# Decoder layer on eight cores: loads, weight order and first tiles of the value stage rearranged

## What was changed

- `xload` holds four token tiles in place of two, the first four are asked for at once, and each later one when the scaling of the tile four before it is done. The rotation tables, which lie in the enlarged area, are asked for after tile 15 is scaled.
- Weight blocks 0 and 1 are asked for at the start, blocks 2 and 3 once tile 3 has landed.
- The norm weights, the group-norm weights and the convolution weights come through ScalarE's queue into `Sf`; ScalarE copies their transposes out of PSUM after the first tile's root, and VectorE waits for them ahead of its first multiplication by the norm weight.
- VectorE scales all 17 tiles of the stage. Its order is scale n, norm-weight multiplication n, scale n+1.
- The first four tiles do their first 8 matmuls (weight block 0) tile after tile, each behind its own transposes; their last 8 (weight block 1) follow together.
- There are three groups of units, of 6, 6 and 5 tiles, with `V_NORM` and the new `V_AHEAD` (where ScalarE works on a tile's norm) to match.

The declaration of the two further semaphores is left out of the diff.

```diff
@@ -28,9 +28,10 @@
 RMS_EPS = 1e-6
 GN_EPS = 1e-5
 NSLOT = 4
-V_GROUPS = ((0, 4), (4, 8), (8, 12), (12, 17))
+V_GROUPS = ((0, 6), (6, 12), (12, 17))
 V_UNITS = [(n, cb) for a, b in V_GROUPS for cb in range(2) for n in range(a, b)]
-V_NORM = [n if n < 4 else min(2 * n - 3, V_UNITS.index((n, 0)) - 1) for n in range(17)]
+V_NORM = [n if n < 6 else min(2 * n - 5, V_UNITS.index((n, 0)) - 1) for n in range(17)]
+V_AHEAD = [0 if n < 5 else 1 if n == 5 else V_NORM[n] - 2 for n in range(17)]
 TB = [(0, 512), (512, 512), (1024, 128)]
 TBP = [(0, 512), (512, 512)]
 LG = [math.log(1.0 - 2.0 ** (-5.0 - h)) for h in range(H)]
@@ -192,7 +193,7 @@
 
 
     k.vtok = rx(0, 17 * 1024, BF16).rearrange("p (t c) -> p t c", t=17)
-    k.xload = rx(8704, 2 * D).rearrange("p (a d) -> p a d", a=2)
+    k.xload = rx(8704, 4 * D).rearrange("p (a d) -> p a d", a=4)
     k.kT = rx(8704, 8 * T, BF16).rearrange("p (h t) -> p h t", h=8)
     k.rot = rx(13312, 2 * T).rearrange("p (a t) -> p a t", a=2)
     k.rotp = rx(15616, 2 * TP).rearrange("p (a t) -> p a t", a=2)
@@ -228,7 +229,7 @@
     k.mvst = k.Sf[:, 0:4, :].rearrange("p h e -> p (h e)")
 
     oof = k.oo[:, :, :].rearrange("p a t -> p (a t)")
-    k.gst = oof[:, 0:128]
+    k.gst = k.Sf[:, 0, :]
     k.xn2 = oof.bitcast(BF16)[:, 0:2 * D].rearrange("p (a d) -> p a d", a=2)
     k.t1m, k.t1p = oof[:, 0:T], oof[:, T:T + TP]
     k.rsq, k.t1q = oof[:, 0:640], oof[:, 640:1280]
@@ -368,7 +369,7 @@
 
 def pe_norm(k, pe, n):
     S = k.S
-    pe.wait_ge(*(S["a_xn"] if n % 2 == 0 else S["v_xn"]).at(n))
+    pe.wait_ge(*(S["a_xn"] if n % 2 == 0 and n > 16 else S["v_xn"]).at(n))
     if n > 26:
         pe.wait_ge(*S["v_nev"].at(n - 1))
     elif n >= 2:
@@ -394,11 +395,37 @@
     return ins
 
 
+def pe_v_unit(k, pe, idx, half):
+
+    S, W = k.S, k.W
+    n, cb = V_UNITS[idx]
+    if idx >= 4:
+        pe.wait_ge(*S["a_v"].at(*V_UNITS[idx - 4]))
+    src, t0 = (k.hprevT, 128 * n) if n < 8 else (k.hT, 128 * (n - 8))
+    for kc in range(KC) if half is None else range(8 * half, 8 * half + 8):
+        ins = pe.matmul(psf(k, idx % 4), src[:, kc, t0:t0 + 128], W.tile(k.wv[cb][kc // 8])[:, kc % 8, :], start=kc == 0, stop=kc == KC - 1)
+    if half != 0:
+        ins.then_inc(*S["p_v"].tick(n, cb))
+
+
 def pe_v(k, pe):
 
     S, W = k.S, k.W
-    nn = 0
+    for n in range(4):
+        pe_norm(k, pe, n)
+        if n == 0:
+            pe.wait_ge(*W.landed(k.wv[0][0]))
+        pe.wait_ge(*S["v_nev"].at(n))
+        pe_v_unit(k, pe, n, 0)
+    pe.wait_ge(*W.landed(k.wv[0][1]))
+    for n in range(4):
+        if n == 2:
+            pe_norm(k, pe, 4)
+        pe_v_unit(k, pe, n, 1)
+    nn = 5
     for idx, (n, cb) in enumerate(V_UNITS):
+        if idx < 4:
+            continue
         while nn < 17 and V_NORM[nn] <= idx:
             pe_norm(k, pe, nn)
             nn += 1
@@ -406,12 +433,7 @@
             pe.wait_ge(*W.landed(j))
         if cb == 0:
             pe.wait_ge(*S["v_nev"].at(n))
-        if idx >= 4:
-            pe.wait_ge(*S["a_v"].at(*V_UNITS[idx - 4]))
-        src, t0 = (k.hprevT, 128 * n) if n < 8 else (k.hT, 128 * (n - 8))
-        for kc in range(KC):
-            ins = pe.matmul(psf(k, idx % 4), src[:, kc, t0:t0 + 128], W.tile(k.wv[cb][kc // 8])[:, kc % 8, :], start=kc == 0, stop=kc == KC - 1)
-        ins.then_inc(*S["p_v"].tick(n, cb))
+        pe_v_unit(k, pe, idx, None)
         for j in k.wv[cb]:
             k.used[j] = ("p_v", (n, cb))
 
@@ -1053,7 +1075,7 @@
     act.activation(out=k.xn2[:, j, :], in_=xt, func=AF.Square, accum_out=k.stat[:, so:so + 1]).then_inc(*S["a_ss"].tick(n))
     act.wait_ge(*S["a_ss"].at(n))
     act.activation(out=k.stat[:, so + 1:so + 2], in_=k.stat[:, so:so + 1], func=AF.Sqrt, bias=RMS_EPS, scale=1.0 / D).then_inc(*S["a_ms"].tick(n))
-    if j == 0:
+    if j == 0 and n > 16:
         act.wait_ge(*S["v_rs"].at(n))
         act.activation(out=k.xn2[:, j, :], in_=xt, func=AF.Copy, scale=k.stat[:, so + 2:so + 3]).then_inc(*S["a_xn"].tick(n))
 
@@ -1082,9 +1104,11 @@
     S = k.S
     nn = 0
     for idx, (n, cb) in enumerate(V_UNITS):
-        while nn < 17 and V_NORM[nn] - 2 <= idx:
-            act.wait_ge(*S["d_x%d" % (nn % 2)].at(nn))
-            act_norm(k, act, nn, k.xload[:, nn % 2, :])
+        while nn < 17 and V_AHEAD[nn] <= idx:
+            act.wait_ge(*S["d_x%d" % (nn % 4)].at(nn))
+            act_norm(k, act, nn, k.xload[:, nn % 4, :])
+            if nn == 0:
+                act_setup(k, act)
             nn += 1
         act.wait_ge(*S["p_v"].at(n, cb))
         act.activation(out=k.vtok[:, n, 512 * cb:512 * cb + 512], in_=psf(k, idx % 4), func=AF.Copy).then_inc(*S["a_v"].tick(n, cb))
@@ -1399,12 +1423,20 @@
         act.activation(out=k.stat[:, 1:2], in_=k.stat[:, 0:1], func=AF.Sqrt, bias=RMS_EPS, scale=1.0 / D).then_inc(*S["a_fms"].tick(t))
 
 
-def act_program(k, act):
+def act_setup(k, act):
     S = k.S
     act.wait_ge(*S["p_setup"].at("g"))
     act.activation(out=k.gT[:, :, :].rearrange("p a k -> p (a k)"), in_=psf(k, 0, 64), func=AF.Copy)
     act.activation(out=k.gnT[:], in_=psf(k, 0, 8, 64), func=AF.Copy)
     act.activation(out=k.cwT[:, :, :].rearrange("p k c -> p (k c)"), in_=psf(k, 0, 24, 72), func=AF.Copy).then_inc(*S["a_setup"].tick("g"))
+
+
+def act_program(k, act):
+    S = k.S
+    for i, g in enumerate((k.ln_mix_g, k.ln_mem_g, k.ln_xa_g, k.ln_ffn_g)):
+        act.dma_start(out=k.gst[16 * i:16 * i + 16, :], in_=g.rearrange("(kc p) -> kc p", p=128)).then_inc(*S["d_setup"].tick("g", i))
+    act.dma_start(out=k.gst[64:72, :], in_=k.ret_gn_g.rearrange("(kc p) -> kc p", p=128)).then_inc(*S["d_setup"].tick("gn"))
+    act.dma_start(out=k.gst[72:96, :], in_=k.conv_w.rearrange("k (kc p) -> (k kc) p", p=128)).then_inc(*S["d_setup"].tick("conv"))
     act_v(k, act)
     act_k(k, act)
     act_heads(k, act)
@@ -1424,7 +1456,7 @@
     j, so = n % 2, 4 * (n % 2)
     dve.wait_ge(*S["a_ms"].at(n))
     dve.reciprocal(out=k.stat[:, so + 2:so + 3], in_=k.stat[:, so + 1:so + 2]).then_inc(*S["v_rs"].tick(n))
-    if j == 1:
+    if j == 1 or n < 17:
         dve.wait_ge(*S["v_rs"].at(n))
         dve.tensor_scalar(out=k.xn2[:, j, :], in0=xt, scalar1=k.stat[:, so + 2:so + 3], scalar2=None, op0=ALU.mult).then_inc(*S["v_xn"].tick(n))
 
@@ -1460,17 +1492,11 @@
 
 def dve_v(k, dve):
     S = k.S
-    ns = no = 0
-    for idx in range(len(V_UNITS)):
-        while ns < 17 and V_NORM[ns] - 2 <= idx:
-            dve_norm_scale(k, dve, ns, k.xload[:, ns % 2, :])
-            if no < 17 and V_NORM[no] <= idx and ns > no:
-                dve_v_out(k, dve, no)
-                no += 1
-            ns += 1
-        while no < 17 and V_NORM[no] <= idx:
-            dve_v_out(k, dve, no)
-            no += 1
+    for n in range(17):
+        dve_norm_scale(k, dve, n, k.xload[:, n % 4, :])
+        if n == 0:
+            dve.wait_ge(*S["a_setup"].at("g"))
+        dve_v_out(k, dve, n)
 
 
 def dve_v_out(k, dve, n):
@@ -1851,7 +1877,6 @@
 
 def dve_program(k, dve):
     S = k.S
-    dve.wait_ge(*S["a_setup"].at("g"))
     dve_v(k, dve)
     dve_k(k, dve)
     dve_heads(k, dve)
@@ -1886,7 +1911,9 @@
         src = k.ck if i < 8 else k.cv
         pool.dma_start(out=k.ring[:, n % 4, :], in_=src[hd, i % 8]).then_inc(*S["d_c%d" % (n % 4)].tick(n))
 
-    weights(0, k.wxo[0][0])
+    weights(0, 2)
+    pool.wait_ge(*S["d_x3"].at(3))
+    weights(2, k.wxo[0][0])
     pool.wait_ge(*S["p_op"].at(0, 3, NT - 1))
     for n in range(4):
         cache(n)
@@ -1913,24 +1940,22 @@
 
     def x_tile(n):
         src = k.xprev[128 * n:128 * n + 128, :] if n < 8 else srcs[n - 8]
-        sp.dma_start(out=k.xload[:, n % 2, :], in_=src).then_inc(*S["d_x%d" % (n % 2)].tick(n))
+        sp.dma_start(out=k.xload[:, n % 4, :], in_=src).then_inc(*S["d_x%d" % (n % 4)].tick(n))
 
     x_tile(0)
     sp.dma_start(out=k.identf[:], in_=k.c_ident).then_inc(*S["d_setup"].tick("ident"))
-    for i, g in enumerate((k.ln_mix_g, k.ln_mem_g, k.ln_xa_g, k.ln_ffn_g)):
-        sp.dma_start(out=k.gst[16 * i:16 * i + 16, :], in_=g.rearrange("(kc p) -> kc p", p=128)).then_inc(*S["d_setup"].tick("g", i))
-    sp.dma_start(out=k.gst[64:72, :], in_=k.ret_gn_g.rearrange("(kc p) -> kc p", p=128)).then_inc(*S["d_setup"].tick("gn"))
-    sp.dma_start(out=k.gst[72:96, :], in_=k.conv_w.rearrange("k (kc p) -> (k kc) p", p=128)).then_inc(*S["d_setup"].tick("conv"))
-    x_tile(1)
-    for n in range(2, 17):
-        sp.wait_ge(*(S["a_xn"] if n % 2 == 0 else S["v_xn"]).at(n - 2))
+    for n in range(1, 4):
         x_tile(n)
-        if n == 4:
+    for n in range(4, 17):
+        sp.wait_ge(*S["v_xn"].at(n - 4))
+        x_tile(n)
+        if n == 8:
             sp.dma_start(out=k.cst[:], in_=k.c_cst).then_inc(*S["d_cst"].tick("cst"))
             sp.dma_start(out=k.m4[:], in_=k.c_m4).then_inc(*S["d_m4"].tick("m4"))
             sp.dma_start(out=k.mask, in_=k.c_mask).then_inc(*S["d_mask"].tick("mask"))
-            sp.dma_start(out=k.rotp, in_=k.c_rotp).then_inc(*S["d_rotp"].tick("prev"))
```

(6 more changed lines are left out.)

## The program it belongs to

```python
def rmsnorm(x, g):
    xf = x.astype(jnp.float32)
    y = xf * lax.rsqrt(jnp.mean(xf * xf, axis=-1, keepdims=True) + RMS_EPS)
    return (y * g.astype(jnp.float32)).astype(x.dtype)
...
def mixer_sublayer(x, pos, s0, conv_buf, ln_g, w_in, conv_w, gn_g, w_out):
    B, T, _ = x.shape
    h = rmsnorm(x, ln_g)
    z = h @ w_in
    R, C = RET_WIDTH, CONV_WIDTH
    q, k, v, g, bg, cg, hin = jnp.split(
        z, [R, 2 * R, 3 * R, 4 * R, 4 * R + C, 4 * R + 2 * C], axis=-1)
    q = rotary(q.astype(jnp.float32).reshape(B, T, RET_HEADS, RET_DIM), pos)
    k = rotary(k.astype(jnp.float32).reshape(B, T, RET_HEADS, RET_DIM), pos) * (RET_DIM ** -0.5)
    v = v.astype(jnp.float32).reshape(B, T, RET_HEADS, RET_DIM)
    o, s_new = retention(q, k, v, s0.astype(jnp.float32))
```

## Where the time went without the edit

| what | value |
|---|---|
| time, median of 2 runs | 2534.29 us (2506.31 to 2562.27) |
| the profiled execution's own time | 2418.06 us |
| its span, slowest of 8 cores | 2416.2 us (others from 2401.0) |
| mean granted TensorE clock, core 7 | 0.966 |
| TensorE matmul busy | 2225.2 us, 92% of the span |
| VectorE busy | 867.0 us, 36% |
| ScalarE busy | 504.8 us, 21% |
| unit matmuls of the value stage (L413) | 63.6 us in the page's group of tiles 0 to 7, 65.1 us in that of tiles 8 to 16, with waits of 24.0 and 3.6 us in front of them |

### Its profile

How to read it: one execution, slowest core, us unless ns; L and a number is a source line. 1 busy time by engine, 2 the same in 40 slices (tenths; PEclk the granted TensorE clock), 3 DMA queues, 4 the chain that set the end, 5 groups by cost and what they waited for, 6 DMA issues and landing times.

```text
span 2416.2 us, 33417 instructions; the slowest of 8 cores (2401.0 to 2416.2 us)
## 1 busy us (share of the span) xinstructions
PE 2225.2 (92%) x13265; PEld 1131.5 (47%) x13265; DVE 867.0 (36%) x1309; ACT 504.8 (21%) x962; POOL 107.2 (4%) x203
## 2 busy tenths in 40 slices
PE   2999997777999987999999899999999999999988
PEld 1444554444555433554454454544544445445443
DVE  1333674443322110524537304143242241340416
ACT  2442355554000000531234200000000000000002
POOL 0000000000000000011111000000000000000000
PEclk9999998888999988999999999999999999999999
DMA  8324133334856765579898334334344443333333
GB/s 208 114 88 88 35 80 106 105 101 111 179 93 109 166 107 104 94 126 153 157 176 147 55 68 71 55 68 77 64 70 70 70 70 61 66 66 67 61 82 157
DMA packets 44842, 238.33 MB, mean 99 GB/s; under 512 B 5300, under 2 KB 8084, under 8 KB 22932
## 3 DMA queue, kind: packets, MB, share of 16 engines
q0 software_dynamic: 28656, 174.11, 41.6%
q1 hardware_dynamic: 16036, 62.09, 7.5%
HBM read 389.69 MB, written 20.59 MB: 170 GB/s over the span
## 4 chain that ended last, share of the span: by engine, by line
PE 82%; DMA 6%; ACT 5%; DVE 3%; issue 3%; SPq 0%; DVEq 0%; POOL 0%; ACTq 0%; POOLq 0%
PE PS L346 41%; PE PS L1026 12%; PE PS L797 5%; PE PS L413 5%; PE PS L715 4%; PE PS L393 3%; PE PS L776 3%; PE PS L999 3%; DMA SL<-w_mix_out 2%; DMA RA<-cv 1%; PE PS L356 1%; PE PS L632 1%; ACT oo L1180 1%; ACT oo L1053 1%; ACT RA L1166 1%
## 5 line engine op out<-in xcount | busy, mean ns | idle before, releaser
L346 PE MATMUL PS<-RH,SL 128*128 128x512 bf16 (+2 forms) x5616 | 928.7, 326 | 2.5 <-DVE RA L1608 2.0
L346 PEld LDWEIGHTS PS<-RH,SL 128*128 128x128 bf16 x5616 | 474.9, 98 | 452.2 <-issue 5.3
L1815 DVE TENSOR_TENSOR RA<-RA,PS 128x512 bf16<-128x512 f32 x132 | 65.3, 550 | 626.0 <-PE PS L346 623.7
L1026 PE MATMUL PS<-SL,RA 128*128 128x512 bf16 x1296 | 282.6, 379 | 0.7
L1835 DVE TENSOR_TENSOR RX<-RX,PS 128x512 f32<-128x512 f32 x360 | 246.1, 687 | 83.8 <-PE PS L1026 52.0
L1387 ACT ACTIVATE RA<-PS 128x512 f32<-128x512 f32 x132 | 55.4, 492 | 908.0 <-PE PS L346 901.1
L1026 PEld LDWEIGHTS PS<-SL,RA 128*128 128x128 bf16 x1296 | 125.7, 98 | 154.7 <-issue 4.9
L715 PE MATMUL PS<-SL,RA 128*128 128x512 bf16 x576 | 135.6, 398 | 19.0 <-DMA SL<-w_mix_out 19.0
L393 PE MATMUL PS<-RH,SL 128*128 128x512 bf16 (+2 forms) x816 | 151.4, 346 | 0.5 <-DVE oo L1443 0.5
L797 PE MATMUL PS<-SL,RA 128*128 128x512 bf16 x576 | 131.7, 382 | 0.1
L776 PE MATMUL PS<-RH,SL 128*128 128x512 bf16 (+1 forms) x672 | 113.6, 325 | 0.5 <-ACT RA L1340 0.5
(11 more groups left out here) (188 smaller groups left out, 1572.9 us busy)
## 6 DMA issues: line engine op xcount, KB each, us to landing
SL<-w_in POOLq DMA_DIRECT2D x24, 1024.0 KB, 10.9
SL<-w_gate POOLq DMA_DIRECT2D x22, 1024.0 KB, 8.6
SL<-w_up POOLq DMA_DIRECT2D x22, 1024.0 KB, 9.4
SL<-w_down POOLq DMA_DIRECT2D x22, 1024.0 KB, 8.2
RA<-ck POOLq DMA_DIRECT2D x32, 512.0 KB, 8.9
RA<-cv POOLq DMA_DIRECT2D x32, 512.0 KB, 10.4
RX<-xp SPq DMA_DIRECT2D x13, 1024.0 KB, 6.4
RX<-xprev SPq DMA_DIRECT2D x8, 1024.0 KB, 9.5
```

Source lines behind the costliest of these rows:

```text
L346: ins = pe.matmul(psf(k, b0 + i, n), w[:, kc, 128 * c:128 * c + 128], src[:, kc, t0:t0 + n], start=kc == 0, stop=kc == KC - 1)
L1026: ins = pe.matmul(psf(k, down_bank(n)), k.hid[:, g % 2, k_, 128 * t:128 * t + 128], w[:, k_, co:co + 512], start=k_ == 0, stop=k_ == 3)
L1815: dve.tensor_tensor(out=k.hid[:, g % 2, i % 4, t0:t0 + n], in0=k.gsb[:, t0:t0 + n], in1=psf(k, bank, n), op=ALU.mult).then_inc(*S["v_hid"] ...
```

## On the chip

Faster: a run takes 0.76% less time than it did.

The changed kernel takes 2402.04 us (median of 11 runs) against 2463.48 us before (median of 10). The ratio of the two is 0.9924, with a 95% interval of 0.9911 to 0.9938. The five quickest runs before lie at 2416.61 to 2420.64 us, so the ratio is worth about 18.4 us (0.0076 of 2420). The profiled executions agree: span 2416.2 us before, 2395.8 us after on the same core (core 7).

The account below looks back on a forecast made before the run. The prediction took late loads feeding TensorE in the value stage as the bound. The stage was to end near 165 us, 32 us earlier, with say 30 us reaching the end, giving 2504 us, range 2470 to 2536 us.

Parts of the forecast that it names:

- The direction, and that the stage's gain reaches the end: Value stage: it ends earlier, and with TensorE busy throughout behind it, nearly all the gain, say 30 us, reaches the end.
- The size: the stage to end at 165 us, 32 us earlier: Value stage: its end, where the key projections start, moves from near 197 us to near 165 us.
- The first half unit at 20 us: Start of the value stage on TensorE: first half unit near 20 us, where the first unit had started at 35.3 us.
- The pace up to tile 3 set by landings, ScalarE and VectorE, 5.5 us a tile, the last first half done near 38 us: Front of the value stage: about 5.5 us a tile; last first half near 38 us, with 10.5 of 132 us done.
- A few microseconds, some 5 in the sum, for TensorE's clock and the later weight blocks together: Value stage: a few microseconds lost to blocks 2 and 3, asked for later, and to TensorE's clock, granted 0.74 before.
- The 122 us behind it nearly dense: Value stage after the first halves: TensorE's remaining 122 us run nearly densely, the norms' 4.5 us on VectorE fitting under two units.
- The wait for tile 16, put at 149.4 to 165.8 us: Tail of the value stage: tile 16, asked for late, causes a wait, with its norm, from 149.4 to 165.8 us, which goes.
- The loads taken as what sets the front, with tile 2 there only at 39.9 us: Front of the value stage: late norm weights (18.9 us) and weight blocks sharing transfers with tiles feed TensorE late.
- A token tile at 3.4 us and a weight block at about 7 us of transfers, four tiles and two blocks in near 30 us: Loads at the start: transfer-engine cost per tile and weight block, putting four tiles and the first two blocks in near 30 us.
- The rival, late blocks 2 and 3 and late rotation tables: Value stage: these loads arrive late, clock stays low longer, stage ends some 15 us later, about 2550 us; slower chance 0.03.
- The time of 2504 us: Whole kernel: predicted time after about 30 us of gain, with 0.88 chance of staying within 2%.

## Review

### Why the prediction was right or wrong

**The main cause of the measured outcome is the engines' order around the first tiles, with VectorE's at its centre.** Before, VectorE's program put a tile's multiplication by the norm weight behind the scaling of a later tile, so tile 0, transposed by 27.6 us, was multiplied only from 32.84 us on, after tile 1 had landed at 28.97 us, and tile 1, transposed by 42.04 us, only from 48.84 us on, behind the scaling of tile 3. With the reordering alone in the kernel before (tile n multiplied ahead of the scaling of tile n+1, tile 0's norm ahead of ScalarE's copies of the norm weights) the value stage ended at 178.99 us against 197.05 us, and the ratio was 0.9933 (0.9917 to 0.9949); the whole change has 178.08 us and 0.9924 (0.9911 to 0.9938). So 18.1 of the 19.0 us come with the order on the slowest cores (17.0 of 19.7 by the means of the eight cores), and the loads, the halves and the groups together add 0.9 us (2.8). How the gain splits between VectorE's order and ScalarE's was not run. An estimate from the trace before: the two waits of ready multiplications, 5.2 us (27.6 to 32.84) and 6.8 us (42.04 to 48.84), make 12.0 us, which would give VectorE's order the larger part. The Trainium skill, in "PSUM — Partial Sum Buffer", section Engine vs sequencer instructions, says that the queues of ScalarE, VectorE and GpSimd are strictly first in, first out. This case's trace agrees: the two ready multiplications waited 5.2 and 6.8 us behind scalings that were not ready.

Step by step:

- *The direction, and that the stage's gain reaches the end.* Right. The stage ended 19.0 us earlier, the span of the profiled core was 20.4 us shorter, and the ratio of the times stands for 18.4 us.
- *The size: the stage to end at 165 us, 32 us earlier.* Wrong; it ended at 178.1 us. The gain was forecast 1.6 times too large (30 us against 18.4). The 13.1 us between 165 and 178.1 are 4.9 us of a late start, 5.9 us of longer turns and 7.3 us in the part behind them, less the 5 us that the forecast had allowed for the clock and the later weight blocks.
- *The first half unit at 20 us.* It started at 24.9 us. No sum stood behind it, and it would have needed norm weights that land well before the 18.9 us of the kernel before. On their own queue they landed at 20.3 us, and TensorE does nothing ahead of them; tile 0 had been scaled since 13.3 us. This term was off by 4.9 us.
- *The pace up to tile 3 set by landings, ScalarE and VectorE, 5.5 us a tile, the last first half done near 38 us.* This is the step that failed most. The turns took 7.8, 6.8 and 6.8 us, and the last first half ended near 48.8 us (46.31 + 2.5), 10.8 us late, of which 4.9 us are the late start. The price left TensorE's own work out. But the turn is one chain: in tile 2's, 2.0 us from the start of the transposes (35.08) to the multiplication (37.10), 2.4 us until the half unit starts (39.53) and 2.3 us until TensorE, in order, comes to the next tile's transposes (41.85), 6.8 us in all. Tiles 2 and 3 were there by 28.8 and 32.0 us, their transposes began at 35.1 and 41.9 us. With tiles scaled and transposed one ahead, the stage ended 6.8 us earlier (171.3 us; 4.6 us by the means of the cores); so the chain, not the landings, set the pace. What binds once it is cut is the landing of tile 2, which then made TensorE wait for 3.3 us.
- *A few microseconds, some 5 in the sum, for TensorE's clock and the later weight blocks together.* Near, but all of it was the clock: with matmuls put into TensorE's gaps, the transposes fell from 1.9 to 1.06 us and the halves from 2.5 us or more to 1.89 us, and the stage ended 7.1 us earlier (170.98 us; 4.9 us by the means of the cores), extra work included. The records show a granted clock of 0.66 to 0.78 from 35 to 50 us, between the levels of 1.2 and 2.4 GHz, where TensorE stood idle for 2.5 us of each turn. The Trainium skill, in "TensorE: Matmul & The Clock Gate", section What's actually happening, says that the full clock is granted by how busy the engine has recently been. The trace agrees with that. This gain and that of working one tile ahead overlap: either alone brought tile 3's half to about 41 us.
- *The 122 us behind it nearly dense.* They took 129.3 us (48.8 to 178.1). The norms did fit under the units: from 65 to 177 us TensorE waited once, for 0.67 us. The largest pieces: the first group of six tiles asks for tile 5's multiplication at once, TensorE waits for it for 2.65 us, and the 32 matmuls behind that wait take 8.66 us in place of 6.91. In the kernel with the order alone, with its first group of four, no such wait stands there. At about 61 to 62 us both kernels had done five units; the change lost its lead at tile 5. That the group of six is the cause is a reading of the two traces, and was not tried by itself.
- *The wait for tile 16, put at 149.4 to 165.8 us.* Misread. The chain of waits leaves TensorE there because ScalarE's work decides the end, but TensorE's own timeline shows units and transposes until 162.2 us and an idle time of 3.60 us, and a following unit of 5.30 us in place of 3.45. About 5.5 us were to be had, not 16. The wait did go; with the reordering alone in the kernel before it was down to 1.37 us already.
- *The loads taken as what sets the front, with tile 2 there only at 39.9 us.* Wrong as the main cause. With the order alone, tile 2 still landed at 36.9 us and the gain was nearly whole. Four buffers in place of two brought nothing (178.08 us, and 178.06 us with two). Undoing every load change in the changed kernel cost 6.4 us (184.46 us; 8.5 us by the means of the cores), undoing the halves 4.0 us (182.05 us; 5.2 us). So the parts do not add up singly: with the loads as before, the new order together with the halves, the larger groups and all scaling on VectorE ended the stage 5.5 us later than the new order alone (184.46 against 178.99 us). Inside the changed kernel the earlier loads and the halves are needed, while the order alone does without either. A reading of the traces, not run by itself, is that halves fill less of the time between two landings than whole units do, and that the group of six asks for two more tiles early.
- *A token tile at 3.4 us and a weight block at about 7 us of transfers, four tiles and two blocks in near 30 us.* The block's price is a slip: 42 us less three tiles of 3.4 us, over four blocks, is 8 us. The fourth tile was in by 32.0 us. This did not set the front.
- *The rival, late blocks 2 and 3 and late rotation tables.* It did not come: no unit waited for blocks 2 and 3, and the key projections waited 0.84 us for ScalarE both before and after.
- *The time of 2504 us.* It was worked out from 2534.29 us, the median of the two runs known then (2506.31 and 2562.27 us), while the profiled execution had taken 2418.06 us. Five of the ten runs of the kernel before lie at 2416.61 to 2420.64 us, so the starting level was about 114 us too high whatever the change did. This term alone puts 2402.04 us outside the range of 2470 to 2536 us: from 2420 us even the 30 us that were forecast would have led to 2390 us.

### What to carry to other kernels

Where an engine works through a fixed program, look in its own timeline for a ready instruction that stands behind one still waiting for a load or for another engine; putting the ready ones first, on VectorE and ScalarE, gave 18 us here with the loads hardly earlier (3 us), where more buffers gave none. Compare all cores before a difference of a few microseconds is believed: the end of this stage differed by 5 us between the cores of one execution. Before a stage's front is called bound by loads, compare each tile's landing with the first use of it by the engine that bounds the stage. A stretch where the chain of waits leaves an engine is not idle time of that engine: read its gaps on its own timeline, and price a handshake between two engines as the sum of its parts at the clock that the gaps leave.

### What the runs showed of the hardware

- Small loads next to large ones land late whichever issuing engine is used. The norm weights on ScalarE's queue are 180 packets of 0.05 MB in all, all asked for by 4.9 us, yet they land at 20.26 us (19.56 us through SyncE's queue in the changed kernel with its loads as before; 18.9 and 18.3 us on average over the cores), while tile 0, 1 MB asked for alongside them, is in use at 8.06 us. Between 8 and 14 us that queue (q10) moved 85 packets, next to 100 of the tiles' (q1) and 115 of the weights' queue (q0). The Trainium skill, in "DMA: Bandwidth & Descriptors", section Queues, rings and completion order, says that a transfer engine takes turns between its queues by packets; the near-equal counts agree.

```profile
q0 software_dynamic: 115, 0.56, 58.0%
q1 hardware_dynamic: 100, 0.74, 43.3%
q10 hardware_dynamic: 85, 0.02, 1.7%
```

- The granted clock stands at 1.00 in the records from 0 to 30 us of the changed kernel, while its first unit's 8 matmuls fill the time from 24.91 to 28.27 us, or 420 ns each, where 16 take 3.45 us (216 ns each) later, from 100.93 to 104.38 us. So the engine was at the lower of its two levels (1.2 and 2.4 GHz), having stood idle until 20.26 us and again for 2.55 us in front of this unit. At the start the duration of a matmul tells the level and the recorded clock does not.
- Useless matmuls in TensorE's gaps made the kernel faster: with 176 of them the ratio to the kernel before was 0.9892 (0.9872 to 0.9912), without them 0.9924 (0.9911 to 0.9938).
